# A decoder trunk on eight cores: the depthwise convolution on four column quarters of TensorE, some ScalarE work on GpSimd, and keys that meet two blocks of queries in one matmul

### What does this kernel compute?

```python
# D_MODEL 1024, SEQ 2048, CONV_CH 256, CONV_KERNEL 31, LRU_WIDTH 256, 8 attention heads of 64
def conformer_conv_mixer(a_val, a_gate, w, b, ln_g, ln_b):
    u = a_val * jax.nn.sigmoid(a_gate)
    u = causal_dwconv(u, w, b)              # 31 taps, each channel by itself
    u = layer_norm(u, ln_g, ln_b)
    return jax.nn.silu(u)
...
def rg_lru(x, w_a, b_a, w_i, b_i, lam):
    ...
    log_a = -LRU_C * r * jax.nn.softplus(-lam)
    a = jnp.exp(log_a)
    bterm = jnp.sqrt(-jnp.expm1(2.0 * log_a)) * (i * x)
    ...                                     # h[t] = a[t] * h[t-1] + bterm[t]
...
# attention: three patterns (window 128, 512, 2048 at dilation 1, 4, 16), each query block
# of 128 meets its own block of keys and the one before, joined by their log-sum-exps
def reference(...):
    for l in range(DEPTH):
        h = rms_norm(x, g_mix_pre[l])
        a_val, a_gate, b_x, b_gate, q, k, v = jnp.split(h @ w_in[l], IN_SPLITS, axis=-1)
        y_a = conformer_conv_mixer(a_val, a_gate, ...)
        y_b = griffin_recurrent_mixer(b_x, b_gate, ...)
        y_c = dilated_attention_mixer(q, k, v, cos, sin)
        y = jnp.concatenate([y_a, y_b, y_c], axis=-1) @ w_out[l]
        x = x + rms_norm(y, g_mix_post[l])
        ...                                 # memory attention, ConvFFN
    return x
```

### What was edited?

The convolution's matrices shrink from 128 x 128 diagonals, one for each tap, to 128 x 32 blocks. SyncE's queue writes X4, where each channel quarter of 32 stands four times on the partitions, shifted by one time step from copy to copy; one matmul over 128 rows then sums four taps of 32 channels into 32 partitions of the bank, and eight of them make the 32 taps (the last is zero). Four quarters of channels go to four column quarters of the array. VectorE builds the matrices (TAPS) in place of ScalarE's diagonals. GpSimd takes the cast of U, the cast ahead of the mean, the squares ahead of the variance, and the square of the decay (a product in place of a second exponential). In the undilated attention pattern a block of keys meets its own and the next block of queries in one matmul of 256 columns, in the scores and in the values. SyncE's loads of values and the copies into X4 are put in one order.

```diff
-            if h:
-                act_diag(act, l, i)
...
-    def act_diag(act, l, part):
-
-        if part == 0:
-            for w in bk.due("act", ("ident", l), ("par",), ("h", l, "mix_pre", 7, 1), *stored(l, 1)):
-                act.wait_ge(*w)
-        for n in range(8 * part, min(8 * part + 8, 62)):
-            ins = act.activation(out=DGS[:, n // 31, n % 31, :], in_=IDENT, func=AF.Identity, scale=par(l, "conv_w", n))
-            if n % 31 == 30:
-                ins.then_inc(*bk.hit("diag", ("diag", l, n // 31)))
-
...
+        if h:
+            dve_taps(dve, l)
...
+    def dve_taps(dve, l):
+
+        for w in bk.due("dve", ("ident", l), ("par",), ("h", l, "mix_pre", 7, 1), *stored(l, 1)):
+            dve.wait_ge(*w)
+        dve.memset(X4[96:128, :, :, TB + 27:], 0.0)
+        for ch in range(2):
+            c0 = PC["conv_w"] + 32 * ch
+            taps = PAR[:, l, c0:c0 + 32].unsqueeze(2).to_broadcast([128, 32, 32])
+            eye = EYE.unsqueeze(1).to_broadcast([128, 32, 32])
+            dve.tensor_tensor(out=TAPS[ch].rearrange("p c a j -> p (c a) j"), in0=eye, in1=taps, op=ALU.mult).then_inc(
+                *bk.hit("diag", ("diag", l, ch)))
+
...
+        if h:
+            for n in range(3):
+                sp_taps(sp, l, n)
...
-            return [(blk[1], blk[1]), (blk[2], blk[2]), (blk[1], blk[2])] + ([(blk[0], blk[1])] if i0 else [])
+            return [(blk[1], slice(128 * i0, 128 * i0 + 256)), (blk[2], blk[2])] + ([(blk[0], blk[1])] if i0 else [])
...
-            return [(i0, c0), (i0 + 1, c1), (i0, c1), (i0 - 1, c0)][:len(unit_parts(u))]
+            return [(i0, slice(256 * i, 256 * i + 256)), (i0 + 1, c1), (i0 - 1, c0)][:len(unit_parts(u))]
...
-            pe.matmul(ps[b + hh][:, 0:wd], IDENT, MSK[:, pat // 2, 0:wd], start=True, stop=False)
+            pe.matmul(ps[b + hh][:, 0:wd], IDENT, MSK[:, pat, 0:wd], start=True, stop=False)
+        c = 0
         for j, (keys, queries) in enumerate(parts):
+            nq = len(range(S)[queries])
+            c += nq
             for hh in range(2):
-                mm = pe.matmul(ps[b + hh][:, 128 * j:128 * j + 128], KT[rows(hh), p, keys], QT[rows(hh), p, queries], start=False,
+                mm = pe.matmul(ps[b + hh][:, c - nq:c], KT[rows(hh), p, keys], QT[rows(hh), p, queries], start=False,
                                stop=j == len(parts) - 1)
...
+        c = 0
         for j, (n, cols) in enumerate(parts):
+            nq = len(range(TB)[cols])
+            c += nq
             for hh in range(2):
-                mm = pe.matmul(ps[4 + hh][:, cols], v_block(p, pat, n, hh), src[:, hh, 128 * j:128 * j + 128], start=False,
+                mm = pe.matmul(ps[4 + hh][:, cols], v_block(p, pat, n, hh), src[:, hh, c - nq:c], start=False,
                                stop=t in LAST and j == len(parts) - 1)
...
+        n = 2 * tb + ch
         if part == 0:
             b, emptied = bk.open_tile(tile, at=6 + ch)
-            for w in bk.due("pe", *emptied, ("diag", l, ch), ("upad", l), ("glu", l, ch, tb)):
+            for w in bk.due("pe", *emptied, ("diag", l, ch), ("x4", l, n)):
                 pe.wait_ge(*w)
-        for j in range(4 * part, min(4 * part + 4, 31)):
-            mm = pe.matmul(ps[6 + ch], DGS[:, ch, j, :], UPB[:, ch, 2 + j + tb * TB:2 + j + (tb + 1) * TB], start=j == 0, stop=j == 30)
+        for c in range(4):
+            mm = pe.matmul(ps[6 + ch][32 * c:32 * c + 32, :], TAPS[ch][:, c, part, :], X4[:, n % 3, c, 4 * part:4 * part + TB],
+                           start=part == 0, stop=part == 7)
...
-            if k == 20:
-                for ch in range(2):
-                    for w in bk.due("act", ("centred", l, ch, tb), *([("full", ("norm", l, tb - 1))] if tb else [])):
-                        act.wait_ge(*w)
-                    act.activation(out=SQ[:, 2 + ch, :], in_=AC[tb % 2][:, ch, :], func=AF.Square).then_inc(*bk.hit("sq", ("norm_in", l, ch, tb)))
...
-            if k == 5:
-                ch, hf = it_at(tb)
-                for w in bk.due("act", ("u", l, tb, 3), *([("full", ("lru", l, tb - 1, 3))] if tb else [])):
-                    act.wait_ge(*w)
-                act.copy(out=UB, in_=U).then_inc(*bk.hit("ub", ("ub", l, tb)))
...
-        for w in bk.due("act", ("conv", l, ch, tb), *([("full", ("mean", l, tb - 1))] if tb else [])):
-            act.wait_ge(*w)
-        act.copy(out=SQ[:, ch, :], in_=AC[tb % 2][:, ch, :]).then_inc(*bk.hit("sq", ("mean_in", l, ch, tb)))
 
...
-            act.activation(out=T1, in_=T1, func=AF.Exp, scale=CST[:, 6 + ch:7 + ch]).then_inc(*bk.hit("beta", ("a2", l, it)))
...
+    def pool_mix(pool, l):
+
+        for t in range(NU + 5):
+            for tb in range(NTB):
+                k = t - PERIOD * tb
+                if k == 5:
+                    for w in bk.due("pool", ("u", l, tb, 3), *([("full", ("lru", l, tb - 1, 3))] if tb else [])):
+                        pool.wait_ge(*w)
+                    pool.tensor_copy(out=UB, in_=U).then_inc(*bk.hit("ub", ("ub", l, tb)))
+                if k in (9, 17):
+                    ch = k // 8 - 1
+                    for w in bk.due("pool", ("conv", l, ch, tb), *([("full", ("mean", l, tb - 1))] if tb else [])):
+                        pool.wait_ge(*w)
+                    pool.tensor_copy(out=SQ[:, ch, :], in_=AC[tb % 2][:, ch, :]).then_inc(*bk.hit("sqp", ("mean_in", l, ch, tb)))
+                if k == 15:
+                    for w in bk.due("pool", ("decay", l, tb)):
+                        pool.wait_ge(*w)
+                    pool.tensor_tensor(out=T1, in0=T2, in1=T2, op=ALU.mult).then_inc(*bk.hit("a2", ("a2", l, tb)))
+                if k == 20:
+                    for ch in range(2):
+                        for w in bk.due("pool", ("centred", l, ch, tb), *([("full", ("norm", l, tb - 1))] if tb else [])):
+                            pool.wait_ge(*w)
+                        a = AC[tb % 2][:, ch, :]
+                        pool.tensor_tensor(out=SQ[:, 2 + ch, :], in0=a, in1=a, op=ALU.mult).then_inc(*bk.hit("sqp", ("norm_in", l, ch, tb)))
 
...
+        for what, n in ([("v", n) for n in range(5)] + [("x4", 3), ("x4", 4), ("v", 5), ("v", 6), ("v", 7),
+                        ("x4", 5), ("x4", 6), ("v", 8), ("v", 9), ("v", 10), ("x4", 7), ("v", 11)]):
+            (sp_values if what == "v" else sp_taps)(sp, l, n)
...
+    def sp_taps(sp, l, n):
+
+        tb, ch = n // 2, n % 2
+        before = [("full", ("conv", l, ch_, tb_)) for tb_, ch_ in [((n - 3) // 2, (n - 3) % 2)] if n >= 3]
+        for w in bk.due("sp", ("upad", l), *[("glu", l, ch, i) for i in range(tb + 1)], ("h", l, "mix_pre", 7, 1), *stored(l, 1), *before):
+            sp.wait_ge(*w)
+        for c in range(4):
+            for i in range(4):
+                at = 2 + i + TB * tb
+                wd = TB + 28 - (i == 3)
+                sp.dma_start(out=X4[32 * i:32 * i + 32, n % 3, c, 0:wd], in_=UPB[32 * c:32 * c + 32, ch, at:at + wd]).then_inc(
+                    *bk.hit("xf%d" % (n % 3), ("x4", l, n), by=16))
+
...
-        "ident": np.eye(128, dtype=np.float32),
+        "ident": np.concatenate([np.eye(128, dtype=np.float32), np.tile(np.eye(32, dtype=np.float32), (4, 1))], axis=1),
```

More of the change, by code:

```diff
@@ L26 @@
 for _n, _w in [("g_mix_pre", 8), ("g_mix_post", 8), ("g_mem_pre", 8), ("g_mem_kv", 8), ("g_mem_post", 8),
-               ("g_ffn_pre", 8), ("g_ffn_post", 8), ("conv_w", 62), ("conv_b", 2), ("conv_ln_g", 2),
+               ("g_ffn_pre", 8), ("g_ffn_post", 8), ("conv_w", 64), ("conv_b", 2), ("conv_ln_g", 2),
                ("conv_ln_b", 2), ("lru_conv_w", 8), ("lru_conv_b", 2), ("lru_b_a", 2), ("lru_b_i", 2),
@@ L31 @@
     _o += _w
-NPAR = _o
+NPAR = -(-_o // 8) * 8
 W_IN_EXT = 2560
 SEMAPHORES = ["setup_sp", "setup_pool", "masks", "xin0", "xin1", "xin2", "xin3", "xin4", "sqv", "xst0", "xst1", "xre0", "xre1", "consts", "full", "sq", "rs", "h", "x",
-              "y", "ynorm", "ws0", "ws1", "ws2", "ws3", "wv", "gw", "csn0", "csn1", "ones_v", "rope", "rot", "mv0", "mv1", "mv2", "mv3", "vs", "vd0", "vd1",
+              "y", "ynorm", "ws0", "ws1", "ws2", "ws3", "wv", "gw", "csn0", "csn1", "ones_v", "rope", "rot", "mv0", "mv1", "mv2", "mv3", "xf0", "xf1", "xf2", "vs", "vd0", "vd1",
               "vr0", "vr1", "vr2", "vr3", "vr4", "pexp", "o_out", "rinv", "attn", "diag", "glu_s", "glu", "conv", "ln", "silu",
-              "bx", "bg", "lam", "lamv", "u", "ub", "gate", "decay", "beta", "lru", "memx", "memn", "km", "vm", "qm", "pm",
+              "bx", "bg", "lam", "lamv", "u", "ub", "gate", "decay", "beta", "a2", "sqp", "lru", "memx", "memn", "km", "vm", "qm", "pm",
               "den", "om", "ug", "halo", "tap", "gelu", "fix", "g", "wd0", "wd1", "wd2", "out"]
@@ L172, in program @@
         sb[n] for n in ("WV", "VS", "GW", "CSN", "RT", "QT", "KT", "VR", "PP", "P2", "OS", "R2", "CA"))
-    UPB, STG, DGS, SGT, AC, BG, BX, UB, U, T1, T2, T3 = (sb[n] for n in ("UPB", "STG", "DGS", "SGT", "AC", "BG", "BX", "UB", "U", "T1", "T2", "T3"))
```

(63 more changed lines are left out.)

### What does the profiler show before the change?

The page is one execution under the profiler, slowest core; times in us unless marked ns, Lnnn a source line. Parts: engine busy times, 40 slices in busy tenths (PEclk is TensorE's granted clock), DMA queues, the critical chain, the costliest instruction groups (busy, mean ns, idle before and its releaser), DMA issues.

```text
span 2416.7 us, 33944 instructions; the slowest of 8 cores (2407.7 to 2416.7 us)
## 1 busy us (share of the span) xinstructions
PE 2188.2 (91%) x12192; PEld 1026.1 (42%) x12192; DVE 1202.8 (50%) x1195; ACT 1282.5 (53%) x1873; POOL 461.0 (19%) x540
## 2 busy tenths in 40 slices
PE   4989888978999999999997998889889999999995
PEld 1434444443434444444433454444534444444342
DVE  3453443354337870787054534343435497339823
ACT  1335887755565642666223568785456555245531
POOL 1100000011103440344010100001200245215520
PEclk9989999999999999999998999999999999999998
DMA  9645111753324454456465631034623445435633
GB/s 208 124 87 131 40 41 32 175 81 59 58 39 68 74 90 66 83 105 116 72 125 127 120 108 35 19 142 77 105 33 47 62 72 91 76 52 109 119 56 100
DMA packets 139811, 206.83 MB, mean 86 GB/s; under 512 B 56192, under 2 KB 70784, under 8 KB 139648
## 3 DMA queue, kind: packets, MB, share of 16 engines
q0 software_dynamic: 72160, 122.52, 34.1%
q1 hardware_dynamic: 67488, 82.14, 11.2%
HBM read 295.63 MB, written 23.07 MB: 132 GB/s over the span
## 4 chain that ended last, share of the span: by engine, by line
PE 64%; ACT 12%; DVE 8%; issue 8%; DMA 5%; SPq 2%; POOL 1%; DVEq 0%; ACTq 0%; POOLq 0%
PE psum L335 29%; PE psum L1220 13%; PE psum L324 7%; PE psum L725 2%; PE psum L663 2%; PE psum L428 2%; PE psum L692 2%; PE psum L660 1%; PE psum L207 1%; SPq L588 1%; DMA WS<-w_up 1%; ACT PP L761 1%; DVE HB L286 1%; PE psum L219 1%; DVE XA L307 1%
## 5 line engine op out<-in xcount | busy, mean ns | idle before, releaser
L335 PE MATMUL psum<-HB,WS 128*128 128x512 bf16 x1664 | 369.0, 382 | 11.9 <-DVE GT L1277 5.0
L335 PE MATMUL psum<-HA,WS 128*128 128x512 bf16 x1664 | 365.6, 379 | 6.1 <-DMA WS<-w_up 2.1
L1220 PE MATMUL psum<-G,WD 128*128 128x512 bf16 x1408 | 308.5, 379 | 0.0
L374 ACT ACTIVATE SQY<-psum 128x1024 bf16<-128x1024 f32 x96 | 98.2, 1023 | 367.0 <-PE psum L1220 250.4
L1320 POOL TENSOR_TENSOR G<-GT,UU 128x1024 bf16<-128x1024 f32 x88 | 216.8, 2463 | 199.6 <-ACT GT L1252 126.5
L335 PEld LDWEIGHTS psum<-HB,WS 128*128 128x128 bf16 x1664 | 162.5, 98 | 213.7 <-issue 23.9
L335 PEld LDWEIGHTS psum<-HA,WS 128*128 128x128 bf16 x1664 | 161.9, 98 | 202.7 <-issue 9.8
L1273 DVE SCALAR_TENSOR_TENSOR GT<-psum,PAR,GT 128x1023 f32<-128x1023 f32 x88 | 112.5, 1279 | 245.0 <-ACT GT L1242 244.3
L1220 PEld LDWEIGHTS psum<-G,WD 128*128 128x128 bf16 x1408 | 137.8, 98 | 166.1
L537 DVE TENSOR_TENSOR RT<-psum,CSN 128x512 f32<-128x512 f32 x128 | 81.0, 684 | 165.1 <-PE psum L324 165.1
L324 PE MATMUL psum<-HA,WS 128*128 128x512 bf16 x512 | 125.4, 402 | 24.0 <-ACT RS L231 12.5
(11 more groups left out here) (152 smaller groups left out, 3192.4 us busy)
## 6 DMA issues: line engine op xcount, KB each, us to landing
WS<-w_up POOLq DMA_DIRECT2D x176, 256.0 KB, 4.0
WD<-w_dn POOLq DMA_DIRECT2D x64, 352.0 KB, 4.9
VR<-vd SPq DMA_DIRECT2D x24, 768.0 KB, 5.0
WS<-w_in POOLq DMA_DIRECT2D x64, 256.0 KB, 5.5
XA<-xT SPq DMA_DIRECT2D x16, 512.0 KB, 11.6
XB<-xT SPq DMA_DIRECT2D x16, 512.0 KB, 17.1
WS<-w_out POOLq DMA_DIRECT2D x32, 256.0 KB, 3.8
WS<-w_mkv POOLq DMA_DIRECT2D x32, 256.0 KB, 5.2
```

The source lines that it names most:

```text
L335: mm = pe.matmul(ps[b + tq], WS[:, s, kc, :], rhs(kc, tq), start=kc == 0, stop=kc == 7)
L374: act.activation(out=SQY[:, slot, :], in_=pair(bk.bank(tile)), func=AF.Square).then_inc(*bk.hit("sq", ("sq", nm, oc)))
L1220: mm = pe.matmul(ps[b + tq], WD[:, n % 3, i, :], G[:, gc, tbs(tq)], start=gc == 0, stop=gc == NGC - 1)
```

### How long did it take before?

| | |
|---|---|
| time, median of 3 runs | 2419.42 us (2418.67 to 2437.94) |
| profiled execution | 2418.35 us, span 2416.7 us on the slowest core |
| busy, share of the span | TensorE 91%, ScalarE 53%, VectorE 50%, GpSimd 19% |
| chain that ended last | TensorE 64%, ScalarE 12%, VectorE 8%, issue 8%, DMA 5% |
| the same by line | projections L335 29%, the feed-forward's output L1220 13%, convolution L725 2%, scores L663 2%, values L692 2% |
| granted TensorE clock in 40 slices | 9 or 8 tenths in every slice; mean of the core 0.968 |
| ScalarE: cast for the mean L810, square L787, cast of U L796, exponential L871 | 9.9, 9.4, 8.2 and 9.1 us in both layers |
| GpSimd: product L1320, 128 x 1024 | 2463 ns each |
| ScalarE: diagonals L483 | 38.0 us in both layers |

### What did the forecast say?

TensorE was taken to set the mixing stage's pace, ScalarE close behind. A gain of 35 us a layer, less some 5 us of queue stall, left 30 us a layer, 60 in both: 2360 us, range 2322 to 2403.

### What happened to the run time?

New time over old: 0.9898, so faster.

The changed kernel takes 2396.18 to 2403.43 us (mean 2400.2 us), against 2418.67 to 2419.97 us (mean 2419.4 us) before in the same comparison: some 19 us faster, where 60 us were forecast. The times of this document are those of undisturbed runs, named singly where only one or two were left, and the ratio on record, 0.9898 with a 95% interval of 0.9861 to 0.9935, comes out with two longer runs of the kernel before, 2437.94 and 2440.25 us, counted in. By that ratio the gain would be 25 us, from 16 to 34 us; by the means it is 19 us.

A forecast was written before the change was run, and what follows sets the result against it.

The forecast's parts named there:

- 60 us were forecast: Whole kernel: net gain of 30 us a layer, 60 us in both, to 2360 us.
- TensorE sets the pace: Mixing stage: TensorE busy 191.28 us of its first 217.70 us, so it sets the pace, ScalarE close behind with 163.88 us.
- 35 us a layer as the gain in the stage: Mixing stage: taken from about 32 us of convolution and at most 12 us of wide matmuls, as not all comes back.
- the 18 us of ScalarE's relief: Mixing stage: ScalarE hands over 24 copies, squares and exponentials, 36.6 us in both layers or 18 us in one.
- The matmuls themselves shrank as forecast: Convolution in the mixing: four matmuls side by side take 0.3 to 0.4 us a step instead of about 0.86 us.
- a lower granted clock: Less serious risk: TensorE's granted clock falls as it idles more; no size or chance of its own given.
- Up to 12 us a layer: Attention scores and values in the mixing: two of eight matmuls fewer in each of 32 units, at most 12 us a layer.
- near 30 us of issues of tap copies: SyncE's queue during the projection: 48 early tap copies hold it near 30 us while rotations and value stores wait.
- some 5 us of stall a layer: Projection ahead of the mixing: TensorE, busy throughout its 68.60 us, may stall some 5 us behind the tap copies.

### Why was the prediction wrong?

**The main cause.** The mixing stage follows not TensorE's work alone but the order of ScalarE and VectorE, and little of what TensorE saves becomes time. With the convolution on column quarters and the wide matmuls but no work on GpSimd, TensorE's busy time in layer 0's mixing fell from 209.79 to 189.30 us, while the stage went from 239.0 to 231.9 us: of 20.5 us taken away, 13.4 us returned as idle time, 5.5 us of it in longer waits for ScalarE's exponentials and VectorE's copy of the output, 5.8 us in waits for the load of the values (2.7 to 3.5 us on five other cores of that trace). That kernel's time was 0.999 (0.9978 to 1.0001) of the time before. The pieces on GpSimd alone, with the old convolution, gave 0.9935 (0.9918 to 0.9953). So of the 19 us measured, the part that relieved ScalarE brings about 16 us by itself, and the convolution with the wide matmuls about 2 us.

The two parts add within the stage. Time from the first to the last of the stage's 80 masks (a mask is the matmul that opens the scores of a step, one attention unit), in us, on the slowest core of each trace:

| | layer 0 | layer 1 |
|---|---|---|
| before | 233.9 | 233.5 |
| convolution and wide matmuls, without GpSimd | 226.5 | 225.2 |
| GpSimd's pieces only | 225.2 | 226.0 |
| the change | 220.1 | 217.0 |

The kernel without GpSimd's part wins 7.4 and 8.3 us here, but its stage begins 5.4 us later in layer 0 (at 213.2 us, before at 207.8 us), and between the two stages it loses 5.1 us (950.1 us, before 945.0 us). 15.7 - 10.5 = 5.2 us are left on the slowest cores of the traces, and 2 us in the comparison of runs. That the tap copies cause the later start is shown for layer 0 by the copies spread among the rotations: the stage then began at 208.7 us.

**The step that failed.** The forecast read 191.28 us of TensorE's work in 217.70 us as "TensorE sets the pace" and counted 35 us a layer as the gain in the stage, most of TensorE's saving; the 18 us of ScalarE's relief were no term of their own. Measured, the stage of the change is 13.8 and 16.5 us shorter, and TensorE's saving brings only 7.4 and 8.3 us of it. The matmuls themselves shrank as forecast: the four of a step took 0.33 us in place of 0.87 us. What was wrong is the overlap. A share of 88% is a mean over two kinds of steps. In steps where TensorE had work without a gap, the gain is there in full: in layer 0 the first steps take 1.95 us in place of 2.50 us. (In layer 1 of the same core they take 2.6 us, at a granted clock of 0.50.) Where a time block ends it is gone: from step 18 to step 25 it takes 24.1 us in place of 23.7 us, and from step 54 to step 59 25.2 us in place of 25.1 and 26.1 us. The traces show why, in layer 1 (start us, us, what; idle time before it and what ended it), first the kernel before, then the changed one:

```profile
1454.94 0.59 PE L660 MATMUL psum<-MSK,IDENT 128*128 128x512 bf16 x2 [2.32 <-ACT P L761]
```

```profile
1437.96 1.29 DVE L944 SCALAR_TENSOR_TENSOR AC<-psum,AC 128x512 f32<-128x512 f32 x2
1438.80 3.02 POOL L904 TENSOR_TENSOR SQY<-AC 128x512 bf16<-128x512 f32 x2 [9.54 <-DVE AC L944]
1439.17 1.75 DVE L994 TENSOR_TENSOR T<-T,T 128x1024 f32<-128x1024 f32 x1
...
1441.03 2.94 DVE L997 TENSOR_TENSOR_SCAN T<-T,T 128x1024 f32<-128x1024 f32 x1
...
1443.89 1.25 DVE L982 SCALAR_TENSOR_TENSOR U<-BX,PAR,U 128x1024 f32<-128x1024 f32 x1
...
1445.13 1.21 DVE L1004 TENSOR_TENSOR BG<-T,BG 128x1024 bf16<-128x1024 f32 x1
...
1447.46 1.21 DVE L915 COPY OS<-psum 128x1024 f32<-128x1024 f32 x1
...
1448.82 0.63 ACT L787 ACTIVATE R<-OS 64x512 f32<-64x512 f32 x1 [5.65 <-DVE OS L915]
...
1450.72 1.00 ACT L776 ACTIVATE P<-psum 128x1024 bf16<-128x1024 f32 x1
...
1451.87 1.01 PE L667 MATMUL psum<-MSK,IDENT 128*128 128x512 bf16 x2 [5.96 <-ACT P L776]
```

VectorE works without a pause, in its own order, from the layer norm's sum through the recurrence to the copy of the output; ScalarE waits 5.65 us for the copy before it takes the next exponential, and TensorE for the exponential. A faster TensorE arrives earlier and waits 5.96 us, where before it waited 2.32 us at that place. With the recurrence's last parts put behind the copy this wait fell to 1.33 us, the step from 7.1 to 2.4 us, and the kernel's time to 2384.6 and 2392.61 us.

**The lower clock.** The forecast called a lower granted clock less serious and gave it no term. Over layer 0's mixing it was 0.96 before, 0.90 on the core of the kernel without GpSimd's part that is read above, and 0.89 after the change. By an estimate from two cores of the changed kernel (in the last section), 0.06 less holds TensorE some 8 us longer in a layer's mixing for the same matmuls. So of a saving that would have been near 29 us at an equal clock, in that kernel some 8 us went to the clock and 13.4 us to waits, and 7.1 us became time.

**The wide matmuls.** Up to 12 us a layer were allowed for fewer instructions. With narrow ones in their place the kernel took 2397.69 us in its one run, among the changed kernel's times, and the stage, from first to last mask, took 220.2 and 217.1 us, against 220.1 and 217.0 us. A matmul of 256 columns stands in for two of 128, and the columns stay. In the tail, without convolution, such a step took 1.70 us before and 1.69 us after.

**SyncE's queue.** The forecast was near 30 us of issues of tap copies and some 5 us of stall a layer, and the size was right for layer 0. The issues took 30.90 us, and the stage began 5.5 us later in layer 0; between the stages 8.3 us were added. What was missed is the load of the values: it came at 220.30 us in place of 208.33 us, and layer 0's step 6 took 9.59 us in place of 2.79 us (2.4 to 10.2 us on the cores with all matmuls in the trace). With the copies spread among the rotations the kernel took 2386.26 to 2394.5 us; that wait stayed.

**GpSimd beside VectorE.** This was not in the sum. VectorE's product in the recurrence takes 1.80 us in the mean in place of 1.22 us and its scan 2.94 us in place of 2.29 us, both in the chain above; with GpSimd's pieces back on ScalarE, in the same kernel, they returned to 1.22 and 2.29 us. It adds 1.2 us to VectorE's work at the end of each time block, and that is less than ScalarE's relief brings.

The Trainium skill, page "SBUF — State Buffer", section "Who interferes with whom", says that VectorE and GpSimd share one pair of ports under an exclusive lock, and that a VectorE instruction with two inputs in SBUF contends with a GpSimd instruction that reads SBUF. The trace agrees: of GpSimd's two squares at the end of a time block, the one that begins before VectorE's product takes 1.04 us, and the one that begins beside it takes 2.02 us.

### What carries over to other kernels?

Before a saving on the busiest engine is counted as time, go through the stage step by step and ask which engine's wait ends last in each; where a chain of other engines closes a step, the saving lengthens the wait. An in-order queue that holds a small copy others need behind long work is found by the idle time's releaser, and moving that work behind the copy can be worth more than making the busiest engine faster. New transfers in a queue are priced with what stands behind them in it, to the last one.

### What was not expected of the hardware?

Four matmuls of 128 rows by 32 columns with 512 moving columns each, in four column quarters, took 0.33 us from the first to the start of the next matmul (214.93 to 215.26 us), where four of 128 x 128 took 0.87 us (209.41 to 210.28 us): 2.6 times as fast, not four times. The rows of the kernel before and of the changed one:

```profile
209.41 1.04 PE L725 MATMUL psum<-UPB,DGS 128*128 128x512 bf16 x4
210.28 0.59 PE L660 MATMUL psum<-MSK,IDENT 128*128 128x512 bf16 x2
```

```profile
214.93 0.40 PE L739 MATMUL psum<-X,TAPS 128*32 128x512 bf16 x4
215.26 0.60 PE L667 MATMUL psum<-MSK,IDENT 128*128 128x512 bf16 x2
```

The Trainium skill, page "TensorE: Matmul & The Clock Gate", section "Part 3: Packing small matmuls — row/col tiling", gives 2.38 times for three column tiles; the trace here has 2.6 times for four.

The granted clock of TensorE in layer 0's mixing was 0.95 to 0.96 on the eight cores before, 0.89 to 0.93 with the convolution but without GpSimd's part, and 0.88 to 0.92 after the change. In the slice that holds the longer wait for the values it was at its lower level, 1.2 GHz in place of 2.4 GHz:

```profile
228.32:235.82 7.50, 4.17 (x26) 1.70 (x26) 0.00 (x0) 0.60 (x1) 0.00 (x0) 0.50 0.98 309
```

And in the chain above, a pair of masks takes 1.01 us behind the wait of 5.96 us, where one takes 0.60 us ahead of it. The clock shows in the busy time. Layer 1's mixing in the changed kernel, on a core with a granted clock of 0.93 and on one with 0.88:

```profile
1372.70:1591.00 218.30, 182.54 (x1905) 96.76 (x1906) 106.03 (x116) 165.45 (x210) 30.36 (x25) 0.93 0.30 91
```

```profile
1386.70:1609.10 222.40, 189.52 (x1904) 98.10 (x1905) 105.38 (x115) 165.47 (x208) 29.86 (x24) 0.88 0.30 92
```

The same matmuls hold TensorE 7.0 us longer at 0.05 less; at that rate, an estimate, the fall from 0.96 to 0.90 is worth some 8 us. TensorE's total idle time does not explain the fall: with the recurrence's last parts put late, it is idle 28 to 34 us in layer 0's mixing, near the 29 us before, and the clock is still 0.90 to 0.94. What the clock cost of the kernel's time was not measured apart.
